# The values' first row block is multiplied behind the keys' first row block, and the square sums use free columns

### What is the reference?

```python
h = rmsnorm(x, norm_mix)
z = einsum('bsd,de->bse', h, w_in)       # columns: q | k | v | p, 512 each
att = dilated_attention(q, k, v)         # 8 heads x 64
mix = concatenate([att, pool_mixer(p)])
x = x + einsum('bse,ed->bsd', mix, w_out)
x = x + peer(rmsnorm(x, norm_ffn))       # 8 heads, top 16 of 128 x 128 experts, rows of expert_u and expert_v
out = rmsnorm(x, norm_final)
```

### What does the change do?

The weights of row block 0 of the values' first unit get a transfer of their own, issued ahead of the transfer of key block 1; the rest of the unit is loaded where the unit was. ScalarE and VectorE split this block behind key block 0, in piece slot 1, and the pieces of key blocks 1 to 7 move up by one slot. TensorE multiplies it directly behind key block 0. The row sums of the squares, the broadcast of the norm and the transposed queries move into columns 384 to 511 (or 256 to 511) of banks that the keys or queries already use, so that the values' banks are free from the start. The warm-up has 10 multiplications instead of 13.

```diff
-WARM_UP = 13
+WARM_UP = 10
...
-        SSQ_BANK, RBC_BANK, Q_BANK, QT_BANK, SQ4_BANK = 6, 7, 4, 5, 7
+        SSQ_BANK, Q_BANK, QT_BANK = 3, 5, 5
+        beside_keys = slice(FRAME, W)
...
         def split_of(u, k4):
-            return KD + KU * (u - U_V) + k4
+            k = KU * (u - U_V) + k4
+            return KD + k if k else 1
+
+        def key_split(k):
+            return k + 1 if k else 0
...
+                if u == U_V:
+                    sp.dma_start(unit(u)[:, 1:], w_units[u][:, 1:]).then_inc(loaded(u)[0], 16)
...
             sp.dma_start(kx[:, 0, W_AT:], keys_x[0][:, 0, W_AT:]).then_inc(kx_in[0], 16)
+            sp.dma_start(unit(U_V)[:, 0], w_units[U_V][:, 0]).then_inc(v0_in, 16)
             sp.dma_start(kx[:, 1], keys_x[0][:, 1]).then_inc(kx_in[1], 16)
...
                 act.activation(sq[:, k], kx_x(k), ACT.Square).then_inc(sq_done, 1)
+                if k == 0:
+                    piece_high(U_V, 0)
...
-            act.activation(sq4[:], ps[:, SQ4_BANK, 0:FRAME], ACT.Copy).then_inc(sq4_out, 1)
-            piece_high(U_V, 0)
+            act.activation(sq4[:].rearrange("p (c t) -> p c t", c=FC), ps[:, 0:FC, beside_keys], ACT.Copy).then_inc(sq4_out, 1)
...
-            for k in range(KD):
+            keys(0)
+            values(0)
+            for k in range(1, KD):
                 keys(k)
...
-                last = pe.matmul(ps[g * PREV:(g + 1) * PREV, SQ4_BANK, 0:FRAME], ones[:, 0:PREV], sq[:, 2 * g + 1],
-                                 start=True, stop=True)
+                for c in range(FC):
+                    last = pe.matmul(ps[g * PREV:(g + 1) * PREV, c, beside_keys], ones[:, 0:PREV],
+                                     sq[:, 2 * g + 1, c * P:(c + 1) * P], start=True, stop=True)
...
-            values(0)
+            values(1)
+            pe.wait_ge(q2_done, 1)
             for j in range(2):
-                last = pe.transpose(ps[:, QT_BANK, j * P:(j + 1) * P], q2[:, j * P:(j + 1) * P], ident[:])
+                last = pe.transpose(ps[:, QT_BANK, W // 2 + j * P:W // 2 + (j + 1) * P], q2[:, j * P:(j + 1) * P], ident[:])
             last.then_inc(qT_done, 1)
-            values(1)
+            values(2)
...
                 dve.wait_ge(kx_in[k], 16)
-                dve.tensor_copy(w_hi[:, k], kx_w(k)).then_inc(key_hi_done, 1)
+                n = key_split(k) % PIECES
+                if key_split(k) >= PIECES:
+                    dve.wait_ge(pieces_used, key_split(k) - PIECES + 1)
+                dve.tensor_copy(w_hi[:, n], kx_w(k)).then_inc(key_hi_done, 1)
...
+                if k == 0:
+                    piece_low(U_V, 0)
```

More of the change, by code:

```diff
@@ L223, in block_program @@
         att_in = sem("att_in")
+        v0_in = sem("v0_in")
         pool_w_in = sem("pool_w_in")
@@ L342, in freed @@
             if U_V <= u < U_P:
-                return piece_lo_done, KD + KU * (u - U_V + 1)
+                return piece_lo_done, split_of(u, KU - 1) + 1
             return w_used, u + 1 - (2 if u >= U_P else 0)
         def split_of(u, k4):
-            return KD + KU * (u - U_V) + k4
+            k = KU * (u - U_V) + k4
+            return KD + k if k else 1
+        def key_split(k):
+            return k + 1 if k else 0
         def pairs_out(n, h):
@@ L363, in load_w @@
                     sp.wait_ge(*freed(u - RING))
-                sp.dma_start(unit(u), w_units[u]).then_inc(loaded(u)[0], 16)
+                if u == U_V:
+                    sp.dma_start(unit(u)[:, 1:], w_units[u][:, 1:]).then_inc(loaded(u)[0], 16)
+                else:
+                    sp.dma_start(unit(u), w_units[u]).then_inc(loaded(u)[0], 16)
             sp.dma_start(kx[:, 0, 0:W_AT], keys_x[0][:, 0, 0:W_AT]).then_inc(x0_in, 16)
             sp.dma_start(kx[:, 0, W_AT:], keys_x[0][:, 0, W_AT:]).then_inc(kx_in[0], 16)
+            sp.dma_start(unit(U_V)[:, 0], w_units[U_V][:, 0]).then_inc(v0_in, 16)
             sp.dma_start(kx[:, 1], keys_x[0][:, 1]).then_inc(kx_in[1], 16)
@@ L412, in _ @@
             pool.tensor_copy(cnt, cnt_bytes[:]).then_inc(cnt_done, 1)
-            pool.wait_ge(piece_lo_done, KD)
+            pool.wait_ge(piece_lo_done, key_split(KD - 1) + 1)
             pool.wait_ge(sq_done, KD)
@@ L471, in _, with piece_high @@
             load_table(ACT.Sqrt, 0)
+            def piece_high(u, k4):
+                n = split_of(u, k4)
+                if n == 1:
+                    act.wait_ge(v0_in, 16)
+                else:
+                    act.wait_ge(*loaded(u))
+                    act.wait_ge(pieces_used, n - PIECES + 1)
+                act.activation(w_hi[:, n % PIECES], unit(u)[:, k4], ACT.Copy).then_inc(piece_hi_done, 1)
             for k in range(KD):
@@ L475, in _ @@
                 act.activation(sq[:, k], kx_x(k), ACT.Square).then_inc(sq_done, 1)
[L477 to L481, removed]
+                if k == 0:
+                    piece_high(U_V, 0)
             act.wait_ge(sq4_done, 1)
             act.wait_ge(x_own_done, 1)
-            act.activation(sq4[:], ps[:, SQ4_BANK, 0:FRAME], ACT.Copy).then_inc(sq4_out, 1)
-            piece_high(U_V, 0)
+            act.activation(sq4[:].rearrange("p (c t) -> p c t", c=FC), ps[:, 0:FC, beside_keys], ACT.Copy).then_inc(sq4_out, 1)
             piece_high(U_V, 1)
             act.wait_ge(ssq_done, 1)
-            act.activation(half_std, ps[:, SSQ_BANK, 0:FC], ACT.Sqrt, scale=0.25 / D, bias=eps_sb[:, 0:1]).then_inc(std_done, 1)
+            act.activation(half_std, ps[:, SSQ_BANK, FRAME:FRAME + FC], ACT.Sqrt, scale=0.25 / D, bias=eps_sb[:, 0:1]).then_inc(std_done, 1)
             piece_high(U_V, 2)
@@ L492, in _ @@
             act.wait_ge(rbc_done, 1)
-            act.activation(rbc[:], ps[:, RBC_BANK, 0:FRAME], ACT.Copy).then_inc(rbc_out, 1)
+            act.activation(rbc[:].rearrange("p (c t) -> p c t", c=FC), ps[:, 0:FC, beside_keys], ACT.Copy).then_inc(rbc_out, 1)
             act.wait_ge(w_used, U_Q + 2)
@@ L598, in keys, with values @@
             def keys(k):
-                passes = ((w_hi, x_hi, x_hi_done), (w_hi, x_lo, x_lo_done), (w_lo, x_hi, piece_lo_done))
+                n = key_split(k)
+                passes = ((w_hi, x_hi, x_hi_done, k), (w_hi, x_lo, x_lo_done, k), (w_lo, x_hi, piece_lo_done, n))
                 pe.wait_ge(key_hi_done, k + 1)
-                for i, (w, m, ready) in enumerate(passes):
-                    pe.wait_ge(ready, k + 1)
+                for i, (w, m, ready, at_least) in enumerate(passes):
+                    pe.wait_ge(ready, at_least + 1)
                     for c in range(PAIRS):
-                        last = pe.matmul(ps[:, c, 0:FRAME], w[:, k, c * P:(c + 1) * P], m[:, k],
+                        last = pe.matmul(ps[:, c, 0:FRAME], w[:, n % PIECES, c * P:(c + 1) * P], m[:, k],
                                          start=k == 0 and i == 0, stop=k == KD - 1 and i == 2)
                 last.then_inc(pieces_used, 1)
-            for k in range(KD):
+            def values(k):
+                n = split_of(U_V, k)
+                wh, wl = w_hi[:, n % PIECES], w_lo[:, n % PIECES]
+                pe.wait_ge(piece_lo_done, n + 1)
+                for c in range(FC):
+                    toks = slice(c * P, (c + 1) * P)
+                    pe.matmul(ps[:, V_BANK[c]], x_hi[:, k, toks], wh, start=k == 0, stop=False)
+                    pe.matmul(ps[:, V_BANK[c]], x_hi[:, k, toks], wl, start=False, stop=False)
+                    last = pe.matmul(ps[:, V_BANK[c]], x_lo[:, k, toks], wh, start=False, stop=k == KD - 1)
+                last.then_inc(pieces_used, 1)
+            keys(0)
+            values(0)
+            for k in range(1, KD):
                 keys(k)
@@ L620, in square_sums @@
                 for c in range(FC):
-                    last = pe.matmul(ps[:, SSQ_BANK, c:c + 1], sq4[:, c * P:(c + 1) * P], thirtieth[:, 0:1], start=True, stop=True)
+                    last = pe.matmul(ps[:, SSQ_BANK, FRAME + c:FRAME + c + 1], sq4[:, c * P:(c + 1) * P], thirtieth[:, 0:1], start=True, stop=True)
                 last.then_inc(ssq_done, 1)
@@ L639, in _ @@
             for c in range(FC):
-                last = pe.transpose(ps[:, RBC_BANK, c * P:(c + 1) * P], rcol[:, c:c + 1].broadcast_to([P, P]), ident[:])
+                last = pe.transpose(ps[:, c, beside_keys], rcol[:, c:c + 1].broadcast_to([P, P]), ident[:])
             last.then_inc(rbc_done, 1)
[L644 to L657, removed]
-            values(0)
+            values(1)
+            pe.wait_ge(q2_done, 1)
             for j in range(2):
-                last = pe.transpose(ps[:, QT_BANK, j * P:(j + 1) * P], q2[:, j * P:(j + 1) * P], ident[:])
+                last = pe.transpose(ps[:, QT_BANK, W // 2 + j * P:W // 2 + (j + 1) * P], q2[:, j * P:(j + 1) * P], ident[:])
             last.then_inc(qT_done, 1)
-            values(1)
+            values(2)
             pe.wait_ge(q_diag_done, 4)
@@ L667, in _ @@
```

(15 more changed lines are left out.)

### What did one profiled run look like?

One profiled execution on the slowest core, in us unless ns is written; L12 is line 12 of the kernel. 1 busy time (PEld: TensorE's weight loads), 2 busy tenths in 40 slices (PEclk: granted clock), 3 DMA queues, 4 the chain that ended last, 5 costly groups with the idle time before them and its releaser, 6 DMA issues.

```text
span 290.3 us, 2721 instructions; the slowest of 8 cores (286.2 to 290.3 us)
## 1 busy us (share of the span) xinstructions
PE 199.2 (69%) x931; PEld 98.1 (34%) x931; DVE 178.2 (61%) x477; ACT 56.5 (19%) x121; POOL 94.4 (33%) x96
## 2 busy tenths in 40 slices
PE   8999999999895551852272544375555565499983
PEld 8997778886653310210110111111111111122321
DVE  3794898112498089889965449964554544645552
ACT  3452706410211422012100012000000000000032
POOL 2052593000165220674073222072523252074000
PEclk9988999889998955798599577586575555779999
DMA  6999999999789999999999999999999999999981
GB/s 163 305 330 333 311 351 335 348 342 344 256 222 301 342 345 347 337 326 343 348 332 357 339 342 321 336 326 352 334 332 345 340 343 335 344 344 338 300 283 38
DMA packets 14557, 92.26 MB, mean 318 GB/s; under 512 B 1744, under 2 KB 2128, under 8 KB 4432
## 3 DMA queue, kind: packets, MB, share of 16 engines
q0 software_dynamic: 9792, 67.11, 68.7%
q1 hardware_dynamic: 4608, 24.86, 25.9%
q10 hardware_dynamic: 144, 0.13, 0.1%
HBM read 91.83 MB, written 0.26 MB: 317 GB/s over the span
## 4 chain that ended last, share of the span: by engine, by line
DMA 37%; PE 34%; DVE 15%; issue 4%; ACT 3%; POOL 3%; another core or an unknown queue 2%; POOLq 0%; DVEq 0%
DMA rows<-experts,idx 30%; DMA rows<-experts,half_idx 7%; PE ps L604 6%; DVE rows L1093 5%; PE ps L879 5%; POOL rows L459 3%; PE ps L721 3%; PE ps L654 2%; PE ps L595 2%; DVE diag L1108 2%; PE ps L656 2%; PE ps L655 2%; PE ps L694 2%; PE ps L761 2%
## 5 line engine op out<-in xcount | busy, mean ns | idle before, releaser
L879 PE MATMUL ps<-rows,diag 128*64 128x512 f32 x256 | 89.2, 830 | 79.9 <-DVE diag L1108 78.5
L451 POOL DMA_INDIRECT rows<-experts,idx x60 | 64.1, 1068 | 131.6 <-PE ps L879 89.3
L1093 DVE CUSTOM_DVE_ANT_0 rows<-rows,hf 128x1024 f32<-128x1024 f32 x64 | 77.3, 1223 | 48.1 <-DMA rows<-experts,idx 47.4
L879 PEld LDWEIGHTS ps<-rows,diag 128*64 128x64 f32 x256 | 20.0, 177 | 148.3 <-DVE diag L1108 114.5
L577 ACT ACTIVATE a_gelu<-a_dot,stat 128x2 f32<-128x2 f32 (+1 forms) x34 | 10.0, 295 | 143.7 <-DVE a_dot L1093 143.7
L1108 DVE TENSOR_SCALAR diag<-fold,a_gelu,gates 128x64 f32<-128x64 f32 x64 | 17.9, 334 | 13.3 <-ACT a_gelu L577 11.8
L870 PE MATMUL ps<-x,ident 128*128 128x512 f32 x32 | 17.6, 675 | 0.0
L459 POOL DMA_INDIRECT rows<-experts,half_idx x8 | 9.4, 1173 | 13.5 <-PE ps L879 11.4
L930 DVE TENSOR_TENSOR w_lo<-w_raw,w_hi 128x512 fp32r<-128x512 f32 x8 | 8.2, 1080 | 4.1 <-ACT w_hi L481 4.1
L654 PE MATMUL ps<-w_hi,x_hi 128*128 128x512 f32 x24 | 10.1, 422 | 0.0
L656 PE MATMUL ps<-w_hi,x_lo 128*128 128x512 f32 x24 | 9.6, 401 | 0.0
(11 more groups left out here) (187 smaller groups left out, 260.4 us busy)
## 6 DMA issues: line engine op xcount, KB each, us to landing
w_raw<-w_units SPq DMA_DIRECT2D x14, 1024.0 KB, 20.2
w_more<-w_units SPq DMA_DIRECT2D x4, 1024.0 KB, 16.1
kx<-keys_x SPq DMA_DIRECT2D x2, 904.0 KB, 12.7
kx<-keys_x SPq DMA_DIRECT2D x3, 452.0 KB, 8.2
skT<-sub_keysT SPq DMA_DIRECT2D x1, 1024.0 KB, 19.5
rows<-experts,idx POOLq DMA_INDIRECT x60, 27.1
kx<-keys_x SPq DMA_DIRECT2D x1, 256.0 KB, 3.4
wpl<-w_pool SPq DMA_DIRECT2D x1, 256.0 KB, 28.2
```

Of the source, the lines that this page charges most:

```text
L451: pool.indirect_dma_start(rows[:, j % BUFS], None, experts, bass.IndirectOffsetOnAxis(ap=idx[:, j // TOPK, j % TOPK:j % TOPK + 1], axis=0) ...
L879: last = pe.matmul(ps[c * OWN:(c + 1) * OWN, 0], diag[:, g % DIAGS, i], rows[:, j % BUFS, D + c * W:D + (c + 1) * W], start=False, stop=j ...
L1093: dve.tensor_tensor_reduce(u, u, hf[:], 1.0, 0.0, ALU.mult, ALU.add, a_dot[:, j:j + 1]).then_inc(dots_done, 1)
```

### How long did it take before?

| what | value |
|---|---|
| median of 3 runs | 291.9 us (291.76 to 293.43) |
| the profiled execution's own time | 292.06 us |
| its span, slowest core (core 4) | 290.3 us; the cores 286.2 to 290.3 us |
| busy share PE / DVE / ACT / POOL | 69% / 61% / 19% / 33% |
| data moved | 92.26 MB, mean 318 GB/s over the span |
| of it gathers (q0) / weights and frame (q1) | 67.11 MB / 24.86 MB |
| chain that ended last, by engine | DMA 37%, PE 34%, DVE 15%, issue 4%, ACT 3%, POOL 3% |

### What was expected?

TensorE was taken to bound the span up to 83 us, with gathers filling the DMA engines from 147 us. Terms: -1.1 (warm-up) - 0.5 (waiting) + 0.2 (square sums, copies) = -1.4 us, giving 290.5 us, range 288.9 to 292.2.

### Did it help?

About level: a run takes 0.35% more time than it did.

The changed kernel is slightly slower: 293.9 us (median of 24 runs) against 292.78 us for the kernel before (24 runs), a ratio of 1.0035 with a 95% interval of 1.0019 to 1.0051. By the ratio that is 1.0 us more, where 1.4 us less (290.5 us for 291.9 us) was forecast.

A forecast was written before the change was run, and what follows sets the result against it.

The forecast's parts named there:

- TensorE always works up to 83 us: From 1 to 83 us, gaps at most 0.3 us; time gained before 79 us should come through nearly whole.
- Six warm-up records fewer gain 1.1 us: At the start: six fewer warm-up records, one per 0.17 us, let the keys start about 1.1 us sooner, at 5.6.
- The transfer costs 0.8 us: Ahead of key block 1: the new 256 KB at 330 GB/s moves that block's arrival from 8.1 to 8.9 us.
- the values hold TensorE until 9.8 us: Before key block 1: the moved values' multiplications should keep TensorE working until 9.8 us, past that block's arrival at 8.9.
- 0.5 us of waiting ends: Between key blocks 0, 1 and 2: moved values' multiplications cover TensorE's waits, ending some 0.5 us.
- VectorE's free time: At the early split of the values' block: VectorE's extra subtraction of 0.7 us was said to fit.
- Square sums and strided copies give back 0.1 us each: Some 0.1 us lost to square sums as twelve narrow multiplications for four, and 0.1 us to strided copies.
- The strongest way to the slower side: Late values' block and keys starve TensorE before blocks 1 and 4, 0.8 us each: 292.8 us; no chance of its own.

### Why was the prediction wrong?

The main cause that nothing was gained: the time from the end of the keys to the first gather did not shrink, although 2.05 us of TensorE work had been taken out of it. At full clock it was 50.02 us with all eight blocks of values in it (the kernel before with a longer warm-up) and 50.07 us with seven (the changed kernel). The work itself now stands ahead of the keys' end and lengthens that part. The account of the 50 us closes:

| between keys' end and first gather | us |
|---|---|
| kernel before, full clock, no idle time | 50.02 |
| nine multiplications of the values moved out (scores to first transpose: 14.84 before, 12.79 after) | -2.05 |
| square sums in twelve narrow pieces, alone | +0.74 |
| new idle time of TensorE, 30 to 60 us | +1.35 |
| sum (measured: 50.07) | 50.06 |

That it closes to 0.01 us is partly luck. Mark by mark the three parts changed by +0.59 us (end of the keys to scores: 10.20, now 10.79), -2.05 us and +1.51 us (first transpose to first gather: 24.97, now 26.48). So the first and the last term of the account are off by some 0.15 us each, in opposite directions; why was not looked into.

The idle time sits behind the values. TensorE now reaches the end of the values before the rest of the kernel is ready for it. Core 1 of the kernel before with a longer warm-up (scores, the last pooled sum on VectorE, TensorE's use of the sums), where TensorE does not wait:

```profile
34.80 2.74 PE L667 MATMUL ps<-kT,q_diag 128*128 128x384 f32 x8
...
48.53 0.69 DVE L976 TENSOR_TENSOR sums<-sums,xg 128x512 f32<-128x512 f32 x1
...
50.38 1.09 PE L694 MATMUL ps<-w_raw,sums 128*64 128x128 f32 x16
```

and core 4 of the changed kernel:

```profile
37.44 2.74 PE L683 MATMUL ps<-kT,q_diag 128*128 128x384 f32 x8
...
50.23 0.88 PE L692 MATMUL ps<-ident,pr 128*128 128x128 f32 x6
...
51.35 0.69 DVE L996 TENSOR_TENSOR sums<-sums,xg 128x512 f32<-128x512 f32 x1
51.55 1.28 ACT L479 ACT_TABLE_LOAD   x1
...
52.09 1.09 PE L710 MATMUL ps<-w_raw,sums 128*64 128x128 f32 x16 [0.98 <-DVE sums L996]
...
52.95 0.85 ACT L523 ACTIVATE pT<-ps 128x384 f32<-128x384 f32 x2
53.56 0.52 PE L692 MATMUL ps<-ident,pr 128*128 128x128 f32 x3 [0.38 <-ACT pT L523]
```

VectorE ends its last pooled sum 14.4 us behind the start of the scores in the first (48.53 + 0.69 - 34.80) and 14.6 us in the second: its chain did not get shorter. TensorE wants the sums 15.6 us behind the start of the scores in the first, 1.2 us after they are there, and at 13.7 us in the second. So of the 2.05 us moved only some 1.2 us could have been gained there, and the rest became waiting.

The norm, the softmax, ScalarE's table load and the pooled sums run on VectorE, ScalarE and GpSimd from the end of the keys on, and the values were what TensorE did meanwhile. The changed order still puts two blocks ahead of the scores, but only five instead of six behind them, and five are too few to hide what follows the scores. Work moved ahead of the keys' end hides nothing of this chain and delays its start. Two profiles on one other chip, both with the shorter warm-up, show it: with the values' block multiplied behind key block 3 the keys ended 2.2 us later than with the kernel before (26.3 against 24.2 us in the mean of the cores), the time from there to the first gather was only 0.7 us shorter (50.1 against 50.8 us), and the first gathers started 1.4 us later.

With eight of the block's nine multiplications left out, and computed nowhere else, the kernel took 0.9989 (0.9965 to 1.0013) of the time of the kernel before. There the missing work lay ahead of the scores, TensorE waited in that place instead, and the time from the keys' end to the first gather shrank by 0.7 us at best.

That it became 1.0 us slower is explained only in part. The first cause is the same move: it lengthened the front by 2.2 us and shortened what follows by 0.7 us in the two profiles just compared. The second is the 256 KB in front of key block 1. With the two transfers alone, nothing else changed, the ratio was 1.0082 (1.0051 to 1.0113) from three runs on another chip, against 1.0035 (1.0019 to 1.0051) for the whole change; in that trace the first gathers came only 0.6 to 0.8 us later than in two traces without it. How much each part has in the 1.0 us was not separated.

Point by point:

- The step that failed first: TensorE always works up to 83 us, so what it gains before the first gather comes through nearly whole. Always busy does not mean that less work ends sooner. The chain on the other engines was just as long, and of the 2.05 us taken out of those 50 us nothing was left. The premise was also read from one core only. Core 4, the slowest, hardly waited for key block 1 (0.2 us), but cores 0, 1 and 6 of the same execution waited for it for 1.0 to 1.2 us; and from 16 to 31 us core 4's granted clock was 0.81, which makes TensorE slower against the transfers. Core 4 itself had two gaps of 0.4 us at 76 us, where 0.3 us was called the most.
- Six warm-up records fewer gain 1.1 us. Six records at the 0.17 us given are 1.0 us. The keys did start at 5.2 to 5.4 us on six cores (5.6 and 6.2 us on the others). With the shorter warm-up alone the keys ended at 23.6 to 24.8 us, as on the cores at full clock before (23.9 to 24.7 us), and the kernel took 288.9 and 289.05 us against 288.66 us: the keys' end is bound by the transfers.
- The transfer costs 0.8 us, the values hold TensorE until 9.8 us, and 0.5 us of waiting ends (by the starts that it rests on, 2.3 us apart where 2.1 us of work stand, it is 0.4 us). The cost was sized at 330 GB/s, but at this point the engines moved less: between 4 and 6 us it was 72 to 257 GB/s over the cores of the kernel before, and 14 to 201 GB/s in the changed one. Key block 1 was usable at 8.2 us in the mean of the cores before and at 9.6 us after, leaving out cores 0 and 3, where it was 12.8 and 12.1 us. The splitting of the block, 1.4 us behind its arrival, was only checked against VectorE's free time and not added to the wait. TensorE idled 0.25 to 3.24 us before the block. So the keys' end, which these terms move by 2.2 - 1.1 - 0.5 = 0.6 us, moved by 2.2 us in the mean of the eight cores (24.7 us, then 26.9 us).
- The clock was not in the sum at all. Behind the idle 3.24 us core 0 multiplied at 1.2 GHz until about 17.5 us; its keys ended at 31.2 us against 25.7 to 27.7 us on the seven others, and it set the end, 292.6 us. The Trainium skill, "TensorE: Matmul & The Clock Gate", section "What's actually happening", gives an idle or cold engine half the clock, 1.2 GHz; the trace agrees. With the block behind key block 3, waits of 1.96 and 2.29 us had the same effect on cores 0 and 4, and with the two transfers alone one of 2.39 us on core 7, while core 3 of the changed kernel kept its clock behind 2.62 us.
- Square sums and strided copies give back 0.1 us each. The mechanism was right and the size was wrong: with the square sums alone in twelve narrow pieces the time from the keys' end to the first gather grew by 0.74 us (50.01 to 50.75 us). The copies were not measured by themselves.
- The strongest way to the slower side, 0.9 us slower, was a late values' block and late keys, with TensorE starving before key block 1 and again before key block 4. The first wait came, in front of the values' block. The second did not: behind the block no core of the profiled execution waited during the keys. That its 0.9 us is near the measured 1.0 us is therefore partly luck.

What stays open: how the early loss becomes exactly 1.0 us. In the two profiles of the chip on which the 24 runs were taken the first gather starts at 76.9 us in the mean of the eight cores before and 77.0 us after, because the dips of the clock made the kernel before late; its mean span is nevertheless 288.3 us and the other's 290.0 us. From the first gather to the end the run after took 1.6 us longer (213.0 against 211.4 us in the mean of the cores). The variant with the values behind key block 3, which is the same kernel from there on, took 211.3 us, so this looks like scatter between executions. It was not tested.

### What carries over to other kernels?

Before moving work out of a stretch, measure how long the stretch is without it: leave the work out and look at the distance between two marks of the trace. If another engine's chain fills the distance, the moved work was free where it was. Read the limit of a stage from a core at full clock too, not from the slowest core alone, and count a transfer put at the head of a queue by the rate of that moment, with the splitting behind it. An idle time of 2 to 3 us of TensorE near the start can cost nearly as much again in clock: behind 3.24 us core 0 worked at half rate for 5.7 us, from 11.8 to 17.5 us. The slowest core sets the time, so one of eight is enough.

### What did the hardware show that was not expected?

- The time between two marks of a dependent stretch of some 50 us, here from the keys' end to the first gather, is reproducible to 0.05 us over eight cores at full clock (50.04 to 50.09 us in the changed kernel, 50.00 to 50.02 in the kernel before with a longer warm-up, 50.73 to 50.76 with the square sums alone moved), while whole spans of the same executions differ by 2.6 to 4.6 us. Such a distance resolves terms that no timed comparison could: 0.74 us was plain in it, where the ratio's interval was 0.998 to 1.0051.
- The square sums took 1.59 us as twelve products of 128 columns (24 records) and 0.85 us as four of 384 columns (8 records): some 0.07 us a record against 0.11 us, so a product with a third of the columns takes 0.62 of the time.
- Between 4 and 7 us the DMA engines were far from their later rate of some 330 GB/s, even where they were busy: on core 0 of the changed kernel the rate was 14 GB/s from 4 to 5 us, 105 from 5 to 6 and 141 from 6 to 7, at DMA shares of 0.60, 0.59 and 0.94.
